# Low halves of the neighbourhood values' weights: made by GpSimd instead of VectorE

## The edit

The name `vb` joins the set of lines whose low halves GpSimd makes. The unit counts of the two semaphores, the wait of TensorE and the wait of the loads follow from the set. The two `vb` units of each layer have four pieces each, so 16 pieces of 128x512 change engine.

```diff
-POOLS = {"za", "zb", "ga", "gb", "ya", "iq", "gr", "ms", "yg"}
+POOLS = {"vb", "za", "zb", "ga", "gb", "ya", "iq", "gr", "ms", "yg"}
```

## What the kernel has to compute

```python
def hybrid_layer(x, norm_g, w_in, q_norm_g, k_norm_g, rpb, w_o_attn, w_o_na, w_out, cos, sin):
    h = rms_norm(x, norm_g)
    proj = jnp.einsum('bld,de->ble', h, w_in)
    qa, ka, va, za, qb, kb, vb, zb, ga, gb = split_cols(proj)
    qa = apply_axial_rope(rms_norm(qa.reshape(b, l, ATTN_HEADS, HEAD_DIM), q_norm_g), cos, sin)
    ka = apply_axial_rope(rms_norm(ka.reshape(b, l, ATTN_KV_HEADS, HEAD_DIM), k_norm_g), cos, sin)
    oa = gqa_attention(qa, ka, va) * jax.nn.silu(za)
    ob = neighbourhood_attention(qb, kb, vb, rpb) * jax.nn.silu(zb)
    ...
    return x + jnp.einsum('bld,de->ble', mixed, w_out)
```

## Where the time went without the edit

| What | Value |
| --- | --- |
| time, median of 3 runs | 1170.2 us (1168.37 to 1170.37) |
| the profiled execution's own time | 1169.4 us |
| its span | 1167.6 us |
| PE busy | 1127.6 us (97%) |
| DVE busy | 839.9 us (72%) |
| ACT busy | 601.9 us (52%) |
| POOL busy | 256.2 us (22%) |
| `w_lo` by DVE (line 1316) | 544 pieces, 336.8 us, 664 ns mean |
| `w_lo` by POOL (line 837) | 168 pieces, 223.8 us, 1363 ns mean |
| chain that ended last | PE 79%, DVE 13%, ACT 4%, issue 2%, DMA 1% |

### One profiled run, no edit

How to read it: one execution, slowest core, us unless ns; L and a number is a source line. 1 busy time by engine, 2 the same in 40 slices (tenths; PEclk the granted TensorE clock), 3 DMA queues, 4 the chain that set the end, 5 groups by cost and what they waited for, 6 DMA issues and landing times.

```text
span 1167.6 us, 23037 instructions
## 1 busy us (share of the span) xinstructions
PE 1127.6 (97%) x9152; PEld 1101.9 (94%) x9152; DVE 839.9 (72%) x1884; ACT 601.9 (52%) x964; POOL 256.2 (22%) x214
## 2 busy tenths in 40 slices
PE   6999999999999999999999999999899999999996
PEld 6899999999999999999999999998899999999995
DVE  6964456879544787888766798587867887777666
ACT  6455545553555546544444553574454554444464
POOL 1046553200665714000000008300670000000000
PEclk9999999999999999999999999999999999999998
DMA  6454333354433444555455453325443545544551
GB/s 240 156 181 145 109 114 98 133 179 133 178 136 120 149 142 167 212 185 186 167 185 196 170 198 128 109 73 182 166 159 127 202 169 189 191 170 173 177 203 37
DMA packets 38634, 184.91 MB, mean 158 GB/s; under 512 B 12536, under 2 KB 14840, under 8 KB 19968
## 3 DMA queue, kind: packets, MB, share of 16 engines
q1 hardware_dynamic: 38528, 183.44, 45.0%
HBM read 182.36 MB, written 1.06 MB: 157 GB/s over the span
## 4 chain that ended last, share of the span: by engine, by line
PE 79%; DVE 13%; ACT 4%; issue 2%; DMA 1%; SPq 0%; DVEq 0%; ACTq 0%
PE line L2113 50%; PE result L2113 17%; DVE w_lo L1316 4%; PE line L2418 2%; PE turn L2262 1%; ACT w_hi L859 1%; PE score L2435 1%; PE result L2296 1%; PE score L2239 1%; PE stat L2296 1%; DMA raw<-in_weights 1%; PE score L2243 1%; DVE prod L1987 1%; ACT L872 1%; DVE root L1338 1%
## 5 line engine op out<-in xcount | busy, mean ns | idle before, releaser
L859 ACT ACTIVATE w_hi<-raw 128x2048 fp32r<-128x2048 f32 (+2 forms) x178 | 321.9, 1809 | 91.0 <-PE line L2113 35.9
L837 POOL TENSOR_TENSOR w_lo<-raw,w_hi 128x512 fp32r<-128x512 f32 x168 | 223.8, 1363 | 559.0 <-ACT w_hi L859 559.0
L1316 DVE TENSOR_TENSOR w_lo<-raw,w_hi 128x512 fp32r<-128x512 f32 (+2 forms) x544 | 336.8, 664 | 5.3 <-ACT w_hi L859 3.1
L2113 PE MATMUL line<-x_hi,w_hi 128*128 128x256 f32 (+1 forms) x1072 | 316.5, 295 | 12.4 <-DVE x_lo L1373 8.7
L2113 PE MATMUL line<-x_hi,w_lo 128*128 128x256 f32 (+1 forms) x1072 | 306.2, 286 | 0.0
L2113 PE MATMUL line<-x_lo,w_hi 128*128 128x256 f32 (+1 forms) x1072 | 305.8, 285 | 0.0
L2113 PEld LDWEIGHTS line<-x_hi,w_hi 128*128 128x128 f32 x1072 | 203.9, 190 | 20.7 <-issue 13.5
L2113 PEld LDWEIGHTS line<-x_lo,w_hi 128*128 128x128 f32 x1072 | 203.5, 190 | 1.0
L2113 PEld LDWEIGHTS line<-x_hi,w_lo 128*128 128x128 f32 x1072 | 204.2, 190 | 0.0
L2113 PE MATMUL line<-y_hi,w_hi 128*128 128x256 f32 (+1 forms) x680 | 199.9, 294 | 0.9 <-DVE prod L1647 0.3
L2113 PE MATMUL line<-y_hi,w_lo 128*128 128x256 f32 (+1 forms) x680 | 192.3, 283 | 0.0
(11 more groups left out here) (352 smaller groups left out, 2249.0 us busy)
## 6 DMA issues: line engine op xcount, KB each, us to landing
raw<-in_weights SPq DMA_DIRECT2D x145, 1024.0 KB, 4.8
raw<-in_weights SPq DMA_DIRECT2D x32, 704.0 KB, 4.0
rel_raw<-in_rpb SPq DMA_DIRECT2D x64, 24.0 KB, 4.8
h<-in_tokens SPq DMA_DIRECT2D x2, 544.0 KB, 6.1
raw<-in_weights SPq DMA_DIRECT2D x2, 512.0 KB, 5.8
rbias<-bias_by_distance SPq DMA_DIRECT2D x8, 128.0 KB, 5.2
out<-wide SPq DMA_DIRECT2D x4, 256.0 KB, 2.6
consts<-in_consts SPq DMA_DIRECT2D x1, 896.0 KB, 6.9
```

The source lines that it names most:

```text
L837: pool.tensor_tensor(w_lo[:, u % CUT, at], raw[:, u % RAW, at], w_hi[:, u % CUT, at].bitcast(F32), ALU.subtract).then_inc(lo_pool, 1)
L859: act.activation(w_hi[:, v % CUT, first:n], raw[:, v % RAW, first:n], ACT.Copy).then_inc(hi_cut, 1)
L1316: dve.tensor_tensor(w_lo[:, u % CUT, at], raw[:, u % RAW, at], w_hi[:, u % CUT, at].bitcast(F32), ALU.subtract).then_inc(lo_cut, 1)
L2113: ins = pe.matmul(bank[:, 0:n], stay, move[:, first + k, 0:n], start=(k, m) == (0, 0), stop=(k, m) == (depth - 1, 2))
```

## Forecast, written ahead of the run

VectorE was taken to bound qa to vb, with TensorE nearly full. Longer head-sum waits less the turn's 0.62 us gave 2.6 to 5.8 us lost in all, taken as 3.2: 1173.4 us, range 1169.2 to 1176.8.

## Measured

Slower: a run takes 0.78% more time than it did.

The kernel became slower: 1180.0 us median (1176.62 to 1181.03) against 1170.28 us (1168.37 to 1172.0) for the kernel before in the same runs, a ratio of 1.0078 with a 95% interval of 1.0067 to 1.009. That is 9.7 us more, where 3.2 us more had been forecast, and it lies above the range that was given.

What follows compares the result with a forecast made beforehand.

Steps and rivals of the forecast that it cites:

- VectorE as the engine to watch: From qa to vb of each layer, VectorE was said to work without a gap and carry the chain of waits.
- the limit of the gain: With TensorE nearly full from qa to vb, the change was said to give back at most 1.1 us per layer.
- the two waits that were counted: TensorE's later waits for VectorE in layer 0: 0.51 us for a head sum, 0.62 us for the values' first turn.
- The collision ahead of the last head sum: GpSimd's four pieces meet VectorE's pair and two SBUF rotary steps: 1.9 to 3.5 us more wait at 56.64.
- That leaves 1.3 to 2.9 us lost per layer: Net loss per layer: 1.9 to 3.5 us more head-sum wait, less the turn's 0.62 us; 2.6 to 5.8 us in all.
- the turn's 0.62 us: TensorE's wait for VectorE at the first turn of the values, seen in layer 0, forecast to go.

## Afterwards

### Why the prediction was right in direction and wrong in size

**The main cause.** While GpSimd subtracts, VectorE's operations that take everything from SBUF are held up (a pair of pieces took 3.08 us instead of 1.29), and between the qa and the vb lines VectorE, which in the kernel before has no gap there, makes TensorE wait. With the 16 pieces on GpSimd the kernel took 1180.0 us, 9.7 us more than before; with the pieces cut to 8 of 512 columns, all else the same, 1169.1 us. The kernel before with 16 GpSimd subtractions added that nobody reads or waits for took 1181.36 us, with VectorE doing all that it did. So neither GpSimd's latency nor the hand-over of the pieces is needed for the loss: GpSimd's running beside VectorE makes it. In the change itself TensorE's matmuls waited for VectorE each time, for 3.08 and 3.40 us at the head sum and 0.99 us at a bank.

**VectorE as the engine to watch: right; the limit of the gain: read from one layer.** The prediction said that freeing VectorE can give back at most 1.1 us per layer, since TensorE is nearly full. The run with 8-column pieces, which frees VectorE almost without a collision, was 1.2 us faster in all (0.2 to 2.6 us). Its head-sum waits stayed at 0.51 and 0.55 us, so of the two waits that were counted only the turn's could be had, and that was there in layer 0 alone (0.62 us): in layer 1 of the kernel before, the first turn waited for nothing. From the head-sum wait of 1.50 us that all the kernels share (at 48.9 us in layer 0) to the first turn, that run took 0.79 us less in layer 0 and the same in layer 1.

**The collision ahead of the last head sum: right, with its size.** It was put at 1.9 to 3.5 us per layer and measured 2.78 and 3.09 us. In layer 0 the pair of pieces lost 1.79 us and the two rotary steps 0.42 and 0.60 us, in layer 1 1.99, 0.48 and 0.62 us, within or at the edge of the estimates for each (1.1 to 1.9, and 0.4 to 0.8).

The Trainium skill, "SBUF — State Buffer", section "Who interferes with whom", says that a VectorE instruction with two SBUF inputs contends with a GpSimd instruction that reads SBUF, and that the port pair they share is an exclusive lock. The traces agree: each of VectorE's two pieces took 1.54 us instead of 0.65, GpSimd's four took 6.07 us instead of the 5.0 that four take where VectorE is not in their way, and VectorE's steps with an input in PSUM took the same as before.

**"That leaves 1.3 to 2.9 us lost per layer": the step that failed.** The prediction took the longer wait for the head sum, gave back the turn's 0.62 us in each layer, let the damage end there, and chose 3.2 us out of 2.6 to 5.8 because pieces might miss each other. None missed: VectorE's work has no gap there, GpSimd's four pieces follow each other at once, and the pair of pieces and both rotary steps were hit in both layers. The wait alone came to 2.78 + 3.09 = 5.87 us. But with that, less the one 0.62 us that was there to give back, the same sum gives 5.25 us, still inside the range. What put the time above it lies behind the head sum, where the prediction had no loss: of the 9.35 us that the change cost from that shared wait to the first turn, both layers together, 1.42 + 1.51 = 2.93 us went in the line right behind the sum, at half clock, and most of the last 1.17 us because the turn's gain did not come and a new wait for a bank did.

**The clock: left out of the sum.** The prediction counted a wait as its own length only. Behind the standstills of 3.08 and 3.40 us TensorE's granted clock was 0.50 for about 3 us, and the line cost 1.42 and 1.51 us more. With 20 matmuls put into the wait the clock stayed at 1.00 and the line took 3.46 us again, but TensorE then waited 1.5 and 1.6 us for VectorE at the next bank; the time from the shared wait to the turn, both layers together, went down by only 0.6 us, the median by about 2 us with overlapping intervals. The half clock is thus a visible part of the time, but most of it lies over a delay of VectorE that TensorE would have met at the next bank anyway. The Trainium skill, "TensorE: Matmul & The Clock Gate", section "HAM oscillation — how this bites in real kernels", describes this fall of the clock in a kernel that lets TensorE stand between bursts of matmuls; the trace agrees, with 1.00 before the standstill and 0.50 behind it.

**The second unit: taken as harmless.** The prediction ended the damage of a layer at the head sum. GpSimd's second vb unit then ran beside the last rotary step (in layer 0 one of its steps took 1.29 us instead of 0.49). The last qb line's bank was read at 71.40 instead of 66.05, 1.1 us later than the 4.2 us by which TensorE itself was already late, and TensorE waited 0.99 us for it, which ate the turn's 0.62 us. With the second unit alone on GpSimd and the first on VectorE the kernel took even 1186.26 us: GpSimd then ran 12 us on end beside VectorE's pieces and rotary step, and TensorE stood for 6.57 us in layer 0 and 5.32 us in layer 1.

**Was it the place?** No. Holding the first unit until the head sum was done brought its wait back to 0.50 us, but the kernel took 1178.88 us: TensorE waited 2.3 us for a product bank instead, in each layer. In the kernel before, GpSimd's first piece started at 66.20, when the head norms were over. There VectorE was slowed as well (3.21 us for a pair), but it was close to its own slack: TensorE waited only 0.62 us.

What stays open: how the loss divides exactly between VectorE's delay and the clock, since in the run that kept the clock up TensorE also reached the next bank earlier, and its gain lies within the intervals; and where the 2 us come from by which the two profiled executions differ beyond the 9.35 us (1.3 of them lie in the second block, where the change moved nothing).

### What to carry to other kernels

Before you move elementwise work from VectorE to GpSimd, look at what VectorE does at the very moment when GpSimd would run: count each SBUF-only VectorE operation there as its own time plus 0.4 to 1.0 us beside pieces like these (1.25 us each when nothing is in their way), and look for a place where VectorE has slack or reads PSUM; no run here found one for these 16 pieces. Saved VectorE busy time (7 us here) says nothing by itself. When TensorE comes to stand as long as here (3.1 us and more), count with half the clock behind it, after 2.2 to 2.5 us with the chance of it, and ask what the engine will wait for next before you count its removal as a gain.

### What the runs showed of the hardware that was not expected

- A copy of only 16 columns from SBUF to SBUF on VectorE took 1.12 to 1.17 us beside GpSimd and 0.17 us without it: no less was added than to a 128x512 piece (0.89 us).
- Operations of VectorE with one input in PSUM took the same beside GpSimd, to 0.02 us: 0.43 us (product times sine), 0.44 us (the `stat` step), 0.49 us (the qb scaling).
- Standstills of TensorE of 1.50 us left the granted clock at 1.00 in these stretches, and all of 3.07 us and more (six in three kernels) were followed by 0.50 for about 3 us or longer. Between 2.2 and 2.5 us it went either way: with GpSimd work that nobody reads added to the kernel before, 0.50 came behind 2.20 and 2.29 us but not behind 2.48 us; with the first unit held back, behind 2.28 us but not behind 2.30 us.
